# A third bank for gate products, decay rows requested by SyncE, and masks one place sooner in an encoder trunk

**Profile.** The page is one execution under the profiler, slowest core; times in us unless marked ns, Lnnn a source line. Parts: engine busy times, 40 slices in busy tenths (PEclk is TensorE's granted clock), DMA queues, the critical chain, the costliest instruction groups (busy, mean ns, idle before and its releaser), DMA issues.

```text
span 2076.3 us, 24570 instructions
## 1 busy us (share of the span) xinstructions
PE 1964.0 (95%) x8924; PEld 1263.7 (61%) x8924; DVE 1052.3 (51%) x1924; ACT 530.0 (26%) x1126; POOL 377.4 (18%) x286
## 2 busy tenths in 40 slices
PE   8999999999999999999599999999999999989991
PEld 4555657655556546888355556675555655468870
DVE  3588506544546876111275873354535478641114
ACT  3233312345330011111123332134454200111111
POOL 2322223111120012000223222222222100210003
PEclk9999999999999998999899999999999999999996
DMA  5555658122317415998641211212232182279955
GB/s 220 187 203 201 260 213 324 57 82 92 112 61 297 166 41 221 414 397 309 221 182 41 86 72 56 82 44 79 89 122 88 67 343 77 102 297 424 374 222 192
DMA packets 71782, 369.43 MB, mean 178 GB/s; under 512 B 6080, under 2 KB 8512, under 8 KB 58448
## 3 DMA queue, kind: packets, MB, share of 16 engines
q1 hardware_dynamic: 42656, 278.67, 35.0%
q10 hardware_dynamic: 22096, 64.02, 7.9%
q0 software_dynamic: 6912, 25.17, 3.2%
HBM read 256.64 MB, written 112.25 MB: 178 GB/s over the span
## 4 chain that ended last, share of the span: by engine, by line
PE 82%; DVE 9%; ACT 3%; issue 2%; DMA 1%; POOL 1%; ACTq 0%; DVEq 0%; SPq 0%; POOLq 0%
PE bank L770 35%; PE bank L1681 11%; PE bank L1543 8%; PE bank L1707 5%; PE bank L783 4%; PE bank L1568 3%; PE bank L560 2%; PE bank L748 2%; PE bank L801 2%; PE bank L824 2%; PE bank L880 2%; PE bank L810 2%; DVE x L1880 1%; PE bank L1673 1%; PE bank L865 1%
## 5 line engine op out<-in xcount | busy, mean ns | idle before, releaser
L770 PE MATMUL bank<-hT,ring 128*128 128x384 f32 x1056 | 362.9, 493 | 5.5 <-ACT gbuf L961 5.5
L770 PE MATMUL bank<-x,ring 128*128 128x384 f32 x1056 | 360.7, 490 | 4.2 <-issue 2.9
L770 PEld LDWEIGHTS bank<-hT,ring 128*128 128x128 f32 x1056 | 196.8, 191 | 153.3 <-issue 31.8
L770 PEld LDWEIGHTS bank<-x,ring 128*128 128x128 f32 x1056 | 194.7, 190 | 147.3 <-issue 27.0
L1140 DVE SCALAR_TENSOR_TENSOR reg_a<-cvx,pp,reg_a 128x783 f32<-128x783 f32 x120 | 141.2, 1177 | 4.3
L934 ACT ACTIVATE sums<-bank 128x384 f32<-128x384 f32 x132 | 64.7, 491 | 289.8 <-PE bank L770 287.7
L1101 DVE SCALAR_TENSOR_TENSOR gbuf<-bank,sums 128x384 f32<-128x384 f32 x96 | 53.5, 558 | 138.7 <-PE bank L770 111.1
L2003 DVE SCALAR_TENSOR_TENSOR prob<-prob,bank 128x256 f32<-128x256 f32 x30 | 12.6, 421 | 202.0 <-ACT prob L1776 202.0
L560 PE MATMUL bank<-ring,hT 128*128 128x512 f32 x192 | 89.0, 618 | 1.6 <-ACT hT L579 1.6
L1744 ACT ACTIVATE prob<-x 128x1024 f32<-128x1024 f32 x12 | 12.7, 1060 | 299.6 <-DVE x L1880 299.6
L1543 PE MATMUL bank<-oT,wide 128*128 128x384 f32 x256 | 82.9, 486 | 0.0
(11 more groups left out here) (304 smaller groups left out, 3235.1 us busy)
## 6 DMA issues: line engine op xcount, KB each, us to landing
ring<-in_wd SPq DMA_DIRECT2D x26, 2048.0 KB, 8.4
blocks<-hT SPq DMA_DIRECT2D x16, 3072.0 KB, 20.7
gate_dram<-gbuf ACTq DMA_DIRECT2D x64, 384.0 KB, 2.4
ring<-gate_dram SPq DMA_DIRECT2D x16, 1536.0 KB, 7.5
wide<-in_we SPq DMA_DIRECT2D x8, 2048.0 KB, 14.1
oT<-in_we SPq DMA_DIRECT2D x8, 2048.0 KB
reg_b<-in_we SPq DMA_DIRECT2D x8, 2048.0 KB, 11.7
ring<-in_we SPq DMA_DIRECT2D x8, 2048.0 KB, 14.3
```

The lines of the kernel that those rows point to most:

```text
L770: mm = nc.tensor.matmul(bank[i % 2][:, 0:HALF], w[:, k, :], a[:, k, :], start=(k == 0 and r in (0, 1, 3)), stop=(k == 3), skip_group_check ...
```

**Timings so far.**

| what | layer 0 | layer 1 |
|---|---|---|
| profiled execution 2078.22 us, its span 2076.3 us | | |
| TensorE busy, whole span | 1964.0 us (95%) | |
| stretch of the mLSTM stage | 510 to 640 us | 1535 to 1660 us |
| TensorE busy in it | 123.90 of 130 us | 118.64 of 125 us |
| ScalarE, VectorE busy in it | 52.65, 62.13 us | 49.33, 60.22 us |
| gap of TensorE before an r = 2 product | 1.32 us | 1.58 us |
| gaps behind the eviction at L961 | 0.70, 2.06 us | 0.70, 2.06 us |
| gaps of the scores behind L1269 | 1.42, 0.19, 0.39 us | 1.42, 0.18, 0.38 us |

**Task.**

```python
h = rms_norm(x, norm_mix_g[l])
u = einsum('bsd,dc->bsc', h, w_in)          # partitioned among four mixers
# mLSTM, per head and direction, over all tokens of a request:
log_d = b[:, None] - b[None, :] + i[None, :]        # b: running sum of log forget gates
d     = exp(where(causal, log_d, -1e30) - m_row[:, None])
num   = (q @ k.T * d) @ v;  den = sum(q @ k.T * d)
o_ml  = rms_norm(h_fwd + h_bwd) * sigmoid(o)
# gates of all four mixers, and the sum
g = sigmoid(einsum('bsd,dc->bsc', h, w_gate) + b_gate)   # 1024 -> 4 x 1024
x = x + (sum(g * (branch @ w_branch))) @ w_out
x = x + moe(rms_norm(x))
```

**Modification.** The schedule puts each mask (`decay`) at the end of the place before the one that had it, ahead of the next place's `mls` and `weigh`. From the first gate pair that opens after the last `am` turn, products use banks 0, 1 and 3: r = 0, 2, 4, 6 in one, r = 1 in the second, r = 3 and 5 in the third, and the assignment rotates from pair to pair. Bank 3 is taken from the `ml` turns, which all use bank 2 now and wait for the turn before. The decay rows 2 to 7 are requested by SyncE, 2 to 4 of them between its loads of weight chunks.

```diff
+    def next_mask():
+        i = count.get("decay", 0)
+        if i < 2 * len(pairs):
+            add("decay", *pairs[i // 2], i % 2)
     def decay(n, *key, weigh=None):
-        add("decay", *key)
         if weigh:
             add("weigh", *weigh)
...
-        if count["rowsin"] < len(DECAY_PLACE):
-            add("rowsin", count["rowsin"])
+    next_mask()
     decay(1, *pairs[0], 0)
+    next_mask()
     decay(1, *pairs[0], 1)
+    next_mask()
...
                 decay(1, *pairs[q + 1], j, weigh=(g, hp, j))
                 gate(2 if GROUPS[g][1] == 2 else 1)
+                next_mask()
...
+    turned = [n for n, (kind, i, key) in enumerate(steps) if kind == "turn" and key[0] == "am"][-1]
+    by_three = [key for key, n in opened.items() if n > turned]
...
+            home = i % 2
+            if key[0] == "gate" and (key[1], 0) in by_three:
+                chain = {1: 1, 3: 2, 5: 2}[key[2]] if key[2] in (1, 3, 5) else 0
+                home = (key[1] - (GATE_PAIRS - 1) + 1 + chain) % 3
+            proj_home.append(home)
+            proj_order.append(homes_used[home])
+            homes_used[home] += 1
...
+        proj_bank = [(bank[0], bank[1], bank[3])[home] for home in proj_home]
...
-                pe.wait_ge(proj_ev[i % 2], i // 2)
+                if proj_order[i]:
+                    pe.wait_ge(proj_ev[proj_home[i]], proj_order[i])
+                else:
+                    pe.wait_ge(turn_ev, at[("turn", "am", T - 1)] + 1)
...
         def turn_bank(name, t):
-            return bank[2 + t % 2] if name in ("ml", "cv") else bank[3]
+            return bank[2] if name == "ml" else bank[2 + t % 2] if name == "cv" else bank[3]
...
-                if name in ("ml", "cv") and t >= 1:
+                if name == "cv" and t >= 1:
                     pe.wait_ge(turn_ev, i - 1)
                 elif i >= 1:
                     pe.wait_ge(turn_ev, i)
...
         def mix_sync(sp, layer):
+            def rowsin(i):
+                if i == 2:
+                    sp.wait_ge(pv_mm, units_of["attend"])
+                else:
+                    before = max(k for k in range(i) if DECAY_PLACE[k] == DECAY_PLACE[i])
+                    sp.wait_ge(masked, 2 * before + 2)
+                    sp.wait_ge(decay_done, 2 * before + 2)
+                spread_rows(sp, i)
...
                 load_chunk(sp, layer, c)
+                if c == MIX_CHUNKS - 2:
+                    for i in (2, 3, 4):
+                        rowsin(i)
...
+            for i in range(5, len(DECAY_PLACE)):
+                rowsin(i)
```

More of the change, by code:

```diff
@@ L278, in program @@
             last_proj[chunk_of(*key)] = i
+    turned = [n for n, (kind, i, key) in enumerate(steps) if kind == "turn" and key[0] == "am"][-1]
+    opened = {key[1:3]: n for n, (kind, i, key) in reversed(list(enumerate(steps)))
+              if kind == "proj" and key[0] == "gate" and key[2] == 0}
+    by_three = [key for key, n in opened.items() if n > turned]
+    proj_home, proj_order, homes_used = [], [], [0, 0, 0]
+    for kind, i, key in steps:
+        if kind == "proj":
+            home = i % 2
[5 more added lines that the diff above has]
+            homes_used[home] += 1
     tt, ts_, stt = nc.vector.tensor_tensor, nc.vector.tensor_scalar, nc.vector.scalar_tensor_tensor
@@ L443, in program @@
         a_mix, turn_ev, exp_done, pt_ev = sem("a_mix"), sem("turn_ev"), sem("exp_done"), sem("pt_ev")
-        proj_ev = [sem("proj_ev0"), sem("proj_ev1")]
+        proj_ev = [sem("proj_ev0"), sem("proj_ev1"), sem("proj_ev2")]
         p_mix, cv_tanh = sem("p_mix"), sem("cv_tanh")
@@ L449, in program @@
         ctanh_done, lsig_ln, decay_done = sem("ctanh_done"), sem("lsig_ln"), sem("decay_done")
-        v_mix, glu_done, rope_done, conv_done, cz_done, cn_done = (
-            sem("v_mix"), sem("glu_done"), sem("rope_done"), sem("conv_done"), sem("cz_done"), sem("cn_done"))
+        v_mix, rope_done, conv_done, cz_done, cn_done = (
+            sem("v_mix"), sem("rope_done"), sem("conv_done"), sem("cz_done"), sem("cn_done"))
         max_done, scaled, head_done = sem("max_done"), sem("scaled"), sem("head_done")
@@ L596, in evicted @@
         def evicted(eng, i):
-            eng.wait_ge(proj_ev[i % 2], i // 2 + 1)
-            if i:
-                eng.wait_ge(proj_ev[(i - 1) % 2], (i - 1) // 2 + 1)
+            for home in range(3):
+                n = proj_home[:i + 1].count(home)
+                if n:
+                    eng.wait_ge(proj_ev[home], n)
         def rope(dve, done, part, piece):
@@ L718, in load_branch, with spread_rows @@
             sp.dma_start((wide[:, :], reg_a[:, 0:CW])[c], wb[layer * 2 + c]).then_inc(wb_in[c], 16)
+        def spread_rows(eng, i):
+            q, s = divmod(i, 2)
+            g, hp = q % len(GROUPS), q // len(GROUPS)
+            first, n = GROUPS[g]
+            rows_of = decay_dram[:, 2 * hp + s:2 * hp + s + 1, first * P:(first + n) * P].rearrange("d o c -> o d c")
+            eng.dma_start(decay_place[DECAY_PLACE[i]][:, 0:2 * n * P].rearrange("p (d c) -> p d c", d=2),
+                          rows_of.to_broadcast([P, 2, n * P])).then_inc(decay_in[DECAY_PLACE[i]], 16)
         def wait_chunk(eng, layer, c):
@@ L747, in proj @@
                     n = BW + GATE_ROWS if name == "mo" else 512
-                    mm = nc.tensor.matmul(bank[i % 2][:, 0:n], hT[:, k, u * P:(u + 1) * P], w[:, k, 0:n], **st)
+                    mm = nc.tensor.matmul(proj_bank[i][:, 0:n], hT[:, k, u * P:(u + 1) * P], w[:, k, 0:n], **st)
                 mm.then_inc(proj_mm, 1)
             def gate_rows(i, name, u):
-                pe.wait_ge(proj_ev[i % 2], i // 2)
+                pe.wait_ge(proj_ev[proj_home[i]], proj_order[i])
                 evicted(pe, at[("proj", "mo", T // 2 * (u + 1) - 1)])
                 for t in range(T // 2):
-                    mm = nc.tensor.transpose(bank[i % 2][:, t * P:(t + 1) * P], gate_cols[:, T // 2 * u + t, :], ident)
+                    mm = nc.tensor.transpose(proj_bank[i][:, t * P:(t + 1) * P], gate_cols[:, T // 2 * u + t, :], ident)
                 mm.then_inc(proj_mm, 1)
@@ L769, in product @@
                 for k in range(4):
-                    mm = nc.tensor.matmul(bank[i % 2][:, 0:HALF], w[:, k, :], a[:, k, :], start=(k == 0 and r in (0, 1, 3)),
+                    mm = nc.tensor.matmul(proj_bank[i][:, 0:HALF], w[:, k, :], a[:, k, :], start=(k == 0 and r in (0, 1, 3)),
                                           stop=(k == 3), skip_group_check=True)
@@ L782, in values @@
                 for k in range(4):
-                    mm = nc.tensor.matmul(bank[i % 2][:, 0:BW], a[:, k, p * P:(p + 1) * P], w[:, k, :],
+                    mm = nc.tensor.matmul(proj_bank[i][:, 0:BW], a[:, k, p * P:(p + 1) * P], w[:, k, :],
                                           start=(k == 0 and r in (0, 1, 3)), stop=(k == 3), skip_group_check=True)
@@ L902, in out @@
             def out(ins, i):
-                ins.then_inc(proj_ev[i % 2], 1)
-                act.wait_ge(proj_ev[i % 2], i // 2 + 1)
+                ins.then_inc(proj_ev[proj_home[i]], 1)
+                act.wait_ge(proj_ev[proj_home[i]], proj_order[i] + 1)
             def proj(i, name, u):
-                b, half = bank[i % 2], slice((u % 2) * HALF, (u % 2 + 1) * HALF)
+                b, half = proj_bank[i], slice((u % 2) * HALF, (u % 2 + 1) * HALF)
                 act.wait_ge(proj_mm, i + 1)
@@ L919, in values @@
             def values(i, name, p, r):
-                b = bank[i % 2][:, 0:BW]
+                b = proj_bank[i][:, 0:BW]
                 if (p, r) == (0, 0):
@@ L929, in product @@
             def product(i, name, g, r):
-                b, scale = bank[i % 2][:, 0:HALF], scale_of(name, g)
+                b, scale = proj_bank[i][:, 0:HALF], scale_of(name, g)
                 if r in (0, 2, 3):
@@ L1035, in rowsin @@
             def rowsin(i):
-                q, s = divmod(i, 2)
-                g, hp = q % len(GROUPS), q // len(GROUPS)
-                first, n = GROUPS[g]
                 if i == 0:
@@ L1041, in rowsin @@
                     act.wait_ge(proj_mm, at[("proj", "nv", T // 2 - 1, PRODUCTS - 1)] + 1)
-                elif i == 1:
+                else:
                     act.wait_ge(turn_mm, at[("turn", "am", T - 1)] + 1)
[L1044 to L1052, removed]
+                spread_rows(act, i)
             def ctanh(i):
@@ L1093, in product @@
                     n, hf, held = {1: (0, 0, i - 1), 4: (1, 1, i - 1), 5: (1, 0, i - 3)}[r]
-                    dve.wait_ge(proj_ev[held % 2], held // 2 + 1)
+                    dve.wait_ge(proj_ev[proj_home[held]], proj_order[held] + 1)
                     if name == "gate" and g and r != 5:
@@ L1101, in product @@
                     stt(out_of(name, g, n, hf), b, scale, sums[:, 1 if r == 5 else 0, :], ALU.mult, ALU.add
-                        ).then_inc(proj_ev[i % 2], 1)
-                    dve.wait_ge(proj_ev[i % 2], i // 2 + 1)
```

(10 more changed lines are left out.)

**Effect.** Change in run time: +0.20%.

The changed kernel took 2081.19 us (median of 17 runs, 2074.64 to 2086.01) against 2077.01 us for the kernel before (17 runs, 2075.24 to 2079.03). The ratio is 1.0020, with a 95% interval of 1.0014 to 1.0026: it is slower, by about 4.2 us (0.2%). Its times also lie further apart: 11.4 us from the fastest to the slowest, where the kernel before has 3.8 us. The profiled execution took 2081.25 us, with a span of 2079.1 us against 2076.3 us.

The account below looks back on a forecast made before the run. TensorE was taken to bound the kernel (95% busy). Per layer, 0.7 + 3.5 + 0.8 - 1.2 - 0.9 - 1.3 = 1.6 us at least, about 2.9 us with sooner normalisations; 4.5 us for two layers gave 2072.5 us, within 2068 to 2077 us.

Parts of the forecast that it names:

- The eviction's gaps of 0.70 us and 3.5 us (2.06 us and slow matmuls) would go whole.: TensorE's gaps behind ScalarE's eviction of a pair's last gate product: the third bank removes both, 0.7 + 3.5 us a layer.
- Of the 3.5 us, 0.9 us would come back as a longer wait of the next scores.: Third unit: VectorE's 1.42 us mask starts sooner, ScalarE ends 1.4 us sooner, TensorE arrives 3.5 us sooner; 0.9 us returns.
- 1.2 us more waiting where a mask of 0.89 us moves ahead of the first normalisation.: First normalisation, for which TensorE already waits: mask moved ahead and TensorE arriving 1.5 us sooner cost 1.2 us a layer.
- 0.8 us off the 1.32 us gap, by earlier rows and masks.: TensorE's wait for an eviction queued behind decay exponentials: these start about a microsecond sooner, saving 0.8 us a layer.
- 1.3 us a layer for turns in one bank.: Last turns: the second of each back-to-back pair waits for the first's eviction and hand-over, twice a layer, costing 1.3 us.
- The strongest way to the other side: Wait before the scores exceeds 2 us, then slow matmuls, 1.5 us at two places a layer: 2079 us; no separate chance.

**Why the prediction was wrong.**

The forecast was 2072.5 us, 4.5 us faster; the kernel became 4.2 us slower.

**Main cause.** The third bank moved TensorE's waits instead of removing them, slow matmuls followed them at their new place, and the turns that paid for the bank cost 3.0 us. The two gaps of 0.70 and 2.06 us a layer behind a gate pair's last eviction did go, and the two waits of the scores for VectorE's normalisation grew by 1.3 and 1.9 us in their place (1.42 to 2.73 us, 0.39 to 2.32 us). Slow matmuls, some 1.65 us each time, followed three of these four longer waits, as they had followed the 2.06 us gap in each layer. With the turns put back into two banks alone, the kernel took 2077.72 us, at a ratio to before of 1.0005 (0.9996 to 1.0014) that can't be told from 1. With the third bank alone, and no turn waiting, it took 2076.05 us (0.9994, 0.9985 to 1.0003): the bank by itself makes no difference that these runs show. Beside the earlier masks and SyncE's requests it costs: without the bank, these two took 2073.82 us (0.9989, 0.9980 to 0.9998), and with it, the turns in two banks, 2077.72 us, 3.9 us more in the same group of runs. So of the 4.2 us, masks and requests gained some 2.5 us, the bank beside them took 3.9 us and its turns 3.0 us, which adds up to within half a microsecond; the first two are known to about 2 us each.

In the two profiles the mLSTM stages of both layers together grew by 4.0 us (259.04 to 263.01 us): 3.0 us are the turns, 1.7 us one slow stretch more (three against two), and the rest is -0.7 us. The rest of the program was 1.2 us shorter, so that the spans differ by 2.8 us only.

**Why the gain could not stay.** VectorE's program had a gate product ahead of the normalisation, and that product waits for sums which ScalarE evicts behind its exponentials. At the first of the two waits VectorE stood idle until those sums came and began the normalisation at 532.89 us, at 532.52 us before. However early TensorE arrives, the scores start when that is done. Moving one product behind the value products, with the fifth mask behind the normalisation, took the waits and the slow stretches away: 2062.51 us with three banks, and 2062.53 us with two.

How much of the wait the order of VectorE's program made can be estimated. With the product moved, the normalisation began 1.64 us after the start of the value products (527.24 and 528.88 us). In the changed kernel these started at 528.90 us, so it could have begun at 530.54 us. It began 2.35 us later: 0.84 us idle for the sums, 0.59 us of gate product, 0.92 us of mask. That is nearly all of the wait of 2.73 us, though of VectorE's idle 7.21 us only the last 0.84 us count. The moved product also lets TensorE reach the value products one product sooner, and the mask moved with it; the effects of these were not run apart.

Point by point:

- *The eviction's gaps of 0.70 us and 3.5 us (2.06 us and slow matmuls) would go whole.* They did; TensorE reached the value products 0.94 and 3.7 us sooner.
- *Of the 3.5 us, 0.9 us would come back as a longer wait of the next scores.* This is the step that failed. ScalarE did end 1.4 us sooner, as expected from the earlier mask: its last sums started 10.34 us after the unit's second scores and 11.79 us before (589.93 less 579.59, 589.59 less 577.80). But the gate product started only 0.64 us after these sums had ended, against 0.20 us in the first unit, held by a store of gate rows that had not landed (the trace names that store as what ended 6.28 us of VectorE's idle time). By the same count the normalisation began 2.0 us sooner, where the forecast leaves 2.6 us, and TensorE was ready 4.0 us sooner, where it has 3.5 us. So the wait grew by 1.93 us, the start of the scores moved back by 1.69 us, and 1.65 us of slow matmuls followed, which the sum had at nothing. In all 3.3 us of the 3.7 us were handed back.
- *1.2 us more waiting where a mask of 0.89 us moves ahead of the first normalisation.* Measured 1.31 us; with the masks back in their old places that wait was 0.92 us shorter. That the size came out is luck in part: TensorE came 0.94 us sooner and not 1.5 us, and the normalisation began 0.37 us later, where the forecast leaves it 0.3 us sooner. The slow stretch of 1.7 us behind the wait, in layer 0, was not in the sum.
- *0.8 us off the 1.32 us gap, by earlier rows and masks.* Nothing came off (1.39 us). The mask in question started at 512.17 us in both kernels, since it waited for ScalarE to end the exponentials before it.
- *1.3 us a layer for turns in one bank.* Measured 1.5 us; the mechanism and the size held.
- *The strongest way to the other side*, score waits beyond 2 us with slow matmuls behind them, ending at 2079 us, is near to what happened (2.73 and 2.32 us, three slow stretches instead of four, 2081.19 us), and I gave it too little weight: the sum moved the 2.06 us gap's clock loss to the gains and forgot it where the wait was to reappear.

**Masks and requests.** By themselves, with two banks, they gained: 2073.82 us (0.9989, 0.9980 to 0.9998), in a profile with one slow stretch instead of two. Beside the third bank the masks lost: the changed kernel with the masks alone back in their old places took 2076.97 us (1.0000, 0.9991 to 1.0009), about 4 us less than with them moved, although its turns still waited. Its waits were 1.81 and 2.05 us and its profile had no slow stretch, where the changed kernel had three. Where the turns had two banks, masks and requests together made the kernel with the third bank 1.7 us slower (2077.72 against 2076.05 us), which the noise covers. That the earlier masks help or harm by how long TensorE's single waits become is argued from these; masks without the requests, and the requests alone, were never run with two banks.

**What stays open.** Whether a wait is followed by slow matmuls was seen in one profiled execution of each kernel. In the changed kernel the first wait of the scores was followed by them in layer 0 (2.73 us) and not in layer 1 (2.72 us), and with the third bank alone a wait of 2.04 us was in layer 1 and not in layer 0. That their number differs from execution to execution would explain why the changed kernel's times spread over 11.4 us, those of the kernel before over 3.8 us, and those of the two kernels with the product moved, which have no such waits, over 2.7 and 1.6 us (5 runs each). The mean granted clock of each run points the same way: it was 0.978 in the changed kernel's three longest runs (2084.73 to 2086.01 us) and 0.979 to 0.982 in its four shortest (2074.64 to 2078.18 us). This is argued, not shown. So the split of the loss beyond the turns' 3.0 us is known to about 2 us only. Why some of these waits were followed by slow matmuls and others of the same length were not stays open.

The Trainium skill says in its page "Perfetto Trace Analysis", section "Optimization Strategies", that where the matmul engine waits for others one should optimize the engines that block the critical path. The trace agrees, with the addition that VectorE, the blocking engine, was itself idle before it blocked (7.21 us): what changed the time was the order of the program. The Trainium skill's page "Perfetto Trace Analysis", section "Matmul Optimizations", asks for matmuls back to back, because the engine scales its power with its use. The trace agrees in part: sixteen matmuls took 5.43 us in an unbroken run and up to 7.12 us behind a wait, but not behind every wait.

**What to carry to other kernels.**

Here a buffer that let the bounding engine run ahead was worth only the distance to its next wait. So follow the engine to that wait and ask what sets its end before adding the gain up. The end was set by VectorE, whose urgent work stood in its program behind a product that waited for a third engine. With two banks, moving that one product, and a mask with it, gained about 11 us (2073.82 to 2062.53 us), and the extra bank nothing. When a resource is taken from another stage to pay for a buffer, price that stage's new wait first: it was certain, and the gain was not.

**What the runs showed of the hardware.**

In stages where TensorE was otherwise busy, a single wait of about 2 us was followed, some of the time, by a granted clock at its lower level (1.2 GHz) for part of the matmuls behind it: 0.79 as the mean of an 8.1 us stretch, 1.65 us lost. The profiles have eighteen waits of 1.91 to 2.73 us in these stages. Nine were followed by slow matmuls (1.91, 2.04, 2.06 twice, 2.30, 2.32 twice, 2.43 and 2.73 us) and nine were not (1.91, 2.04 twice, 2.05 three times, 2.72 and 2.73 us twice). Of the shorter waits in the same stages, up to 1.81 us, none was.
